# Where ten leading pairs of a product-key layer are split and multiplied: three low parts earlier, six pairs placed one per three gate blocks

## What was changed

Three low parts of VectorE (pairs 8, 9, 10) are issued at earlier points of the decoding. TensorE runs pair 9 ahead of the rank products, and pair 10 ahead of the wait for the decoded indices. Pairs 11 to 15 follow gate blocks 1, 4, 7, 10 and 13, and pair 16 follows the last block; before, pairs 10 to 16 followed blocks 3, 5, 7, 9, 11, 13 and 15.

```diff
+AFTER = {1: EARLY + 3, 4: EARLY + 4, 7: EARLY + 5, 10: EARLY + 6, 13: EARLY + 7}     # EARLY = 8, QP = 16
 # TensorE
-                for p in range(1, EARLY + 1):
+                for p in range(1, EARLY + 2):
                     hidden(0, p)
 ...
                 ins.then_inc(rout_ps, 1)
-                hidden(0, EARLY + 1)
+                hidden(0, EARLY + 2)
                 pe.wait_ge(rout_dve, L + 1)
                 for n in range(NB):
                     spread(q0 + n, n % 2, n)
-                    if n % 2 and n > 1:
-                        hidden(0, EARLY + 1 + n // 2)
+                    if n in AFTER:
+                        hidden(0, AFTER[n])
+                hidden(0, QP)
 # ScalarE
-                lead(0, range(EARLY - 1, EARLY + 2))
+                lead(0, range(EARLY - 1, EARLY + 3))
                 act.wait_ge(rout_dve, L + 1)
                 for n in range(NB):
                     gates_out(0, 0, n)
-                    if n % 2 and 1 < n < NB - 1:
-                        lead(0, (EARLY + 1 + n // 2,))
+                    if n in AFTER:
+                        lead(0, (AFTER[n],))
 # VectorE
                 dve.tensor_tensor(c16, c16, last(gden[:, 0, :, :], TOPK), ALU.subtract).then_inc(ge_in, 1)
+                low_lead(EARLY)
 ...
                 settle()
+                low_lead(EARLY + 1)
                 n2 = T * PH * TOPK // 2
                 for c in range(2):
                     step(dve.tensor_tensor(prod[:, c]...))
-                low_lead(EARLY)
 ...
                 ins.then_inc(prod_ok, 1)
-                low_lead(EARLY + 1)
                 dve.wait_ge(ge_ok, L + 1)
 ...
                                   last(gden[:, 1, :, :], TOPK), ALU.mult).then_inc(rout_ok, 1)
+                low_lead(EARLY + 2)
                 dve.wait_ge(rout_ps, L + 1)
 ...
                 for n in range(NB):
                     onehots(0, 0, n, first=(L == 0 and n < 2))
-                    if n % 2 and n < NB - 1:
-                        low_lead(EARLY + 2 + n // 2)
+                    if n in AFTER:
+                        low_lead(AFTER[n])
+                    elif n == NB - 2:
+                        low_lead(QP)
                 low(0, 0)
```

More of the change, by code:

```diff
@@ L89 @@
 EARLY = 8
-assert NB == QP
+AFTER = {1: EARLY + 3, 4: EARLY + 4, 7: EARLY + 5, 10: EARLY + 6, 13: EARLY + 7}
+assert NB == QP and max(AFTER.values()) == QP - 1
 M_NORM = 0
```

## What the kernel has to compute

```python
def peer_ffn(x, w_q, sub_keys, u, v):          # 256 tokens, D = 1024, 8 heads, 128 x 128 experts
    q = (x @ w_q).reshape(b, s, 8, 2, 128)
    sc = einsum('bshcd,hcnd->bshcn', q, sub_keys)
    s1, i1 = top_k(sc[..., 0, :], 16);  s2, i2 = top_k(sc[..., 1, :], 16)
    cand, cidx = s1[:, None] + s2[None, :], i1 * 128 + i2      # 16 x 16 candidates per head
    top_s, pos = top_k(cand, 16);  eidx = take_along_axis(cidx, pos)
    gate = softmax(top_s)
    hid = gelu(einsum('btd,bthkd->bthk', x, u[eidx]))
    return einsum('bthk,bthkd->btd', gate * hid, v[eidx])
```

## The kernel as it stood

| | |
|---|---|
| time, median of 3 runs | 2175.52 us (2172.5 to 2176.14) |
| the profiled execution | 2177.89 us, its span 2176.1 us, mean granted clock 0.982 |
| TensorE matmul busy | 2091.5 us (96%) |
| VectorE / ScalarE / GpSimd busy | 1626.9 / 952.7 / 857.5 us (75% / 44% / 39%) |
| chain that ended last | TensorE 87%, VectorE 5%, ScalarE 3% |
| one `hidden` in layer 0, pair 9 | 331.59 to 337.43 us, 5.84 us |
| the same, pair 8 / pair 10 | 318.92 to 327.15 us, 8.23 us / 346.59 to 354.52 us, 7.93 us |
| pair 7 ends (its gelu starts) / pair 16 ends | 312.86 us / 400.45 us |
| two gate blocks on TensorE between pairs 10 and 11 | 354.52 to 356.13 us, 1.61 us |
| rank products done, normalized gates done | 324.37 us, 328.00 us |
| GpSimd busy from 310 to 405 us | 0.00 |

### Profiler output for the unedited kernel

The page is one execution under the profiler, slowest core; times in us unless marked ns, Lnnn a source line. Parts: engine busy times, 40 slices in busy tenths (PEclk is TensorE's granted clock), DMA queues, the critical chain, the costliest instruction groups (busy, mean ns, idle before and its releaser), DMA issues.

```text
span 2176.1 us, 44620 instructions
## 1 busy us (share of the span) xinstructions
PE 2091.5 (96%) x17010; PEld 1901.1 (87%) x17010; DVE 1626.9 (75%) x2747; ACT 952.7 (44%) x1399; POOL 857.5 (39%) x360
## 2 busy tenths in 40 slices
PE   6989988999999999999989999889999999999998
PEld 6977988888898998999878789888889989899997
DVE  5463597998998999667354627989989989986763
ACT  5563443334444444433555534343344444443444
POOL 4533750003444444444555246400043444434444
PEclk9999999999999999999999899999999999999999
DMA  6403443444445455555444034434444544555553
GB/s 237 149 27 118 158 153 111 153 164 172 176 173 176 181 184 173 180 187 193 156 150 160 1 117 161 151 117 155 154 174 176 187 178 173 176 179 185 193 180 111
DMA packets 48522, 342.61 MB, mean 157 GB/s; under 512 B 5536, under 2 KB 6560, under 8 KB 7200
## 3 DMA queue, kind: packets, MB, share of 16 engines
q1 hardware_dynamic: 47984, 337.93, 43.6%
q10 hardware_dynamic: 432, 3.21, 0.4%
HBM read 340.08 MB, written 1.05 MB: 157 GB/s over the span
## 4 chain that ended last, share of the span: by engine, by line
PE 87%; DVE 5%; ACT 3%; issue 2%; POOL 2%; DMA 1%; SPq 0%; ACTq 0%; DVEq 0%; POOLq 0%
PE psum L453 26%; PE psum L454 25%; PE psum L455 25%; PE psum L771 2%; PE psum L780 1%; POOL wl L373 1%; ACT wh L361 1%; DMA ring<-stream 1%; PE psum L596 1%; PE psum L672 1%; PE psum L467 1%; DVE wl L373 1%; PE psum L743 1%; PE psum L664 1%; ACT arena L901 1%
## 5 line engine op out<-in xcount | busy, mean ns | idle before, releaser
L373 POOL TENSOR_TENSOR wl<-ring,wh 128x1024 fp32r<-128x1024 f32 x336 | 832.8, 2499 | 1256.2 <-ACT wh L361 1256.2
L361 ACT ACTIVATE wh<-ring 128x1024 fp32r<-128x1024 f32 x628 | 627.8, 1047 | 399.4 <-PE psum L455 384.8
L453 PE MATMUL psum<-xh,wh 128*128 128x256 f32 (+1 forms) x2320 | 668.0, 288 | 13.4 <-DVE wl L373 12.2
L454 PE MATMUL psum<-xl,wh 128*128 128x256 f32 (+1 forms) x2320 | 659.6, 284 | 0.0
L455 PE MATMUL psum<-xh,wl 128*128 128x256 f32 (+1 forms) x2320 | 659.4, 284 | 0.0
L453 PEld LDWEIGHTS psum<-xh,wh 128*128 128x128 f32 (+1 forms) x2320 | 446.9, 193 | 16.1 <-issue 13.8
L454 PEld LDWEIGHTS psum<-xl,wh 128*128 128x128 f32 (+1 forms) x2320 | 447.3, 193 | 1.3
L455 PEld LDWEIGHTS psum<-xh,wl 128*128 128x128 f32 (+1 forms) x2320 | 446.8, 193 | 0.2
L453 PE MATMUL psum<-wh,Wh 128*128 128x512 f32 (+1 forms) x1056 | 413.0, 391 | 3.8 <-POOL Wl L1218 2.1
L454 PE MATMUL psum<-wl,Wh 128*128 128x512 f32 (+1 forms) x1056 | 408.7, 387 | 0.0
L455 PE MATMUL psum<-wh,Wl 128*128 128x512 f32 (+1 forms) x1056 | 407.6, 386 | 0.0
(11 more groups left out here) (232 smaller groups left out, 2085.0 us busy)
## 6 DMA issues: line engine op xcount, KB each, us to landing
ring<-stream SPq DMA_DIRECT2D x318, 1024.0 KB, 4.8
arena<-keys ACTq DMA_DIRECT2D x2, 1024.0 KB, 6.6
smr<-rows SPq DMA_DIRECT2D x1, 1090.0 KB, 10.9
smr<-rows ACTq DMA_DIRECT2D x1, 1090.0 KB, 5.2
h<-x SPq DMA_DIRECT2D x1, 1024.0 KB, 5.0
out<-h SPq DMA_DIRECT2D x4, 256.0 KB, 2.1
sm<-cols SPq DMA_DIRECT2D x1, 728.0 KB, 9.0
kst<-consts SPq DMA_DIRECT2D x1, 495.0 KB, 7.7
```

The lines of the kernel that those rows point to most:

```text
L361: nc.scalar.activation(wh[:, buffer_of(L, n), c], ring[:, (L * SLOTS + n) % RING, c], ACT.Copy).then_inc(hi_ok, 1)
L373: eng.tensor_tensor(wl[:, b, c], ring[:, (L * SLOTS + n) % RING, c], wh[:, b, c].bitcast(F32), ALU.subtract).then_inc(done, 1)
L453: pe.matmul(o, a[0], b[0], start=start, stop=False, **kw)
L454: pe.matmul(o, a[0], b[1], start=False, stop=False, **kw)
```

## A guess before measuring

TensorE was taken to bound the stage except where VectorE is late. A gain of 7 us per layer, 14 us in two layers, less 2 us for low-clock stretches, gave 2163 us, range 2154 to 2176 us.

## Measured

Run time stayed within half a per cent, down by 0.25%.

| | before | after |
|---|---|---|
| time, median of 20 runs each | 2175.34 us (2167.66 to 2179.47) | 2168.99 us (2160.95 to 2175.81) |
| ratio, 95% interval | | 0.9975 (0.9963 to 0.9986) |
| the profiled execution, span | 2177.89 us, 2176.1 us | 2165.37 us, 2163.4 us |
| TensorE matmul busy | 2091.5 us | 2080.1 us |
| stage, layer 0 and layer 1 | 87.59 and 86.61 us | 87.61 and 83.80 us |

The kernel became 6.35 us faster by the medians (3.0 to 8.0 us by the interval); 12.5 us had been forecast. "Stage" is the time from the gelu of pair 7 to the gelu of pair 16, which are the first points that both kernels share on either side of all that was moved.

A forecast was written before the change was run, and what follows sets the result against it.

The forecast's parts named there:

- Pair 8 without a wait: Each layer: low part done by 312.1 us, before pair 7 ends; the 6.1 us wait and pair 8's low clock go.
- The rank products later, pair 10 over the index copies: Rank products done about 2.4 us later, TensorE idles 1.5 us; pair 10 covers index copies and first one-hot blocks.
- The price of a group: Gate blocks: third block waits about 1.3 us a group, four groups, 6 us with small gaps; group with pair about 10 us.
- The clock: Whole kernel: one or two low-clock stretches, for which 2 us are taken off the gain.
- way to the other side: Gaps between pairs grow to about 4.2 us; clock falls in all ten, 2.2 us each: near 2183 us; slower, chance 0.12.
- The even spacing: Pairs among gate blocks: no separate price; whole change ends pair 16 near 393 us instead of 400.45 us, 7 us per layer.

## Looking back

### Why the change gave less than forecast

"Stage" is the time from the gelu of pair 7 to the gelu of pair 16, read from one profiled execution of each kernel: 87.59 us in layer 0 and 86.61 us in layer 1 before, 87.61 and 83.80 us after.

The main cause of the measured outcome is twofold. The early low parts took the 6.1 us wait of pair 8 and its half clock out of each layer: with them and the early places of pairs 9 and 10, but pairs 11 to 16 spaced as before, the kernel took 2167.38 us. The new spacing then put three gate blocks between two pairs, where buffers reach for two: TensorE waits 1.57 us for the third block, and in five of the ten gaps ahead of pairs 11 to 15 (four of the eight with three blocks) its clock fell to 1.2 GHz in the profiled execution. With zero matmuls in the gaps, which leave the wait and hold the clock at 1.00, the kernel took 2161.86 us instead of 2168.99 us, and its stages 82.44 and 82.45 us. With the third block moved between the halves of its pair, which takes that wait away, the kernel took 2153.48 us and its stages 77.34 and 77.08 us.

Point by point:

- **Pair 8 without a wait.** The prediction had its low part done before pair 7 ends. It was done at 306.99 us, and pair 7 ended at 307.72 us. Pairs 8 and 9 took 5.76 us each at full clock. Before, pair 8 ended 14.33 us after pair 7, and pair 9 10.43 us after pair 8, with the rank products between them. Right.
- **The rank products later, pair 10 over the index copies.** The prediction had 1.5 us idle ahead of the rank products, and the index copies and the first one-hot blocks hidden behind pair 10. Measured: 1.7 to 1.8 us idle; block 0 follows pair 10 without a wait, block 1 after 0.85 us. Nearly right.
- **The price of a group.** "One group with its pair takes about 10 us", and pair 16 was to end about 80 us after pair 7. With the clock held up by the zero matmuls a group takes 10.34 us and the stage 82.4 us. The wait was seen (1.3 us forecast, 1.57 us measured in every group), but too small, and for the first and the last gap, where blocks 1 and 15 wait 0.85 us each, its sum left 0.8 us together. This step failed in size: the term was 2.3 us a layer too small. The prediction also doubled layer 0, while layer 1's stage was 1 us shorter before. So the stages at full clock are 9.3 us shorter than before, where 14 us had been forecast.
- **The clock.** "I take off 2 us for one or two low-clock stretches": this step failed too, in count. There were five in ten gaps, and they cost 6.5 us in the stages of the profiled execution. The prediction had the mechanism as its way to the other side, all ten gaps at 2.2 us each; it fell in half as many, and one such stretch cost 0.9 to 1.5 us in the period it fell in. With the clock held up by the zero matmuls the kernel took 7.1 us less by the medians (2161.86 against 2168.99 us).
- **The even spacing.** The prediction gave it no price of its own; its 14 us are for the change as a whole. With the early low parts and the early pairs 9 and 10, at the old spacing, the kernel took 2167.38 us, ratio 0.9963 (0.995 to 0.9976), which the change's 0.9975 (0.9963 to 0.9986) does not better.

In the stages the two terms missed by about the same: 4.7 us at the price of a group and 4.5 us at the clock, which left 2.8 us of the 12 us forecast. The medians moved by 6.35 us; how much of the difference to 2.8 us lies in unchanged code, and how much in other executions of the stages, the record does not show, as only one execution of each kernel was traced.

What else is open: which execution loses the clock in which gap. Over the 20 runs of the changed kernel the mean granted clock lies between 0.984 and 0.994, the slowest run (2175.81 us) at 0.984 and the fastest (2160.95 us) at 0.994, so the share of half clock differs between runs of the same program. Open too is whether the one-hot buffer or ScalarE's late write of the gates is last in a gap: both end within 0.1 us of each other in the trace, and a third buffer alone was not tried.

### What to carry to other kernels

Before work is spaced evenly, count the buffers: with two of them, groups of two blocks run without a wait here, and the third block of a group waits until the first is multiplied and its buffer filled anew, which cost 1.57 us of TensorE in each group. A gap is also priced by what the clock does in the work behind it, and that price differs between runs of one program; if the gap must stay, matmuls that add zero are a cheap test of how much of the loss is clock. A block placed between the two halves of a long product took both prices away in the four groups of each layer; the last gap, where block 15 still waited 1.84 us for VectorE, then lost the clock.

### What the runs showed of the hardware

The clock fell although TensorE was never idle for longer than 1.57 us in the gap: from the end of pair 11 in layer 0 the engine ran two gate blocks, idled 1.57 us, and was at 1.2 GHz when the third began. In layer 0 it fell even behind the gap ahead of pair 11, with two blocks and 0.85 us as its longest idle time. The five gaps of layer 1 have the same order of work and the same waits, and kept 2.4 GHz in four cases of five. Gaps of two blocks without a wait, 1.6 us long, kept 2.4 GHz throughout: in the kernel before, with the old spacing behind the early low parts, and with the third block between the halves of its pair. With 0.6 us (ahead of block 1) or 1.2 us of zero matmuls in each wait the clock stayed at 1.00 in all ten gaps. The Trainium skill, "TensorE: Matmul & The Clock Gate", Part 1, says that "the default state is throttled, and activity releases the throttle"; the run with the zero matmuls agrees (1.00 in both stages). The same page, under "A second HAM failure mode: psum-queue depth-cycling", tells of a kernel whose short idle times between groups of matmuls made the clock swing between its two levels; the trace of the changed kernel agrees, with 0.84 as the mean of 44 us in layer 0.
